# The last FFN's layer norm: the second token tile's mean and variance from bn_stats of two column halves

## The chip, the cores and the metric

The kernel runs on one core of a Trainium2 chip. The metric is the device time of one execution in microseconds (us). A core has five engines that run their own queues in order and signal each other by semaphores: TensorE (PE, matmuls; PEld is its weight load), VectorE (DVE), ScalarE (ACT), GpSimd (POOL) and SyncE (SP, which only issues DMAs here).

## The reference, cut to what matters

Three transformer-like layers on 256 tokens of width 1024, float32 throughout. The change concerns one place: the layer norm between the second attention layer's output projection and the last FFN.

```python
def layer_norm(x, g, b):
    xf = x.astype(jnp.float32)
    mu = xf.mean(-1, keepdims=True)
    var = jnp.square(xf - mu).mean(-1, keepdims=True)
    return ((xf - mu) * lax.rsqrt(var + LN_EPS) * g + b).astype(x.dtype)

def second_block(...):
...
        mix = jnp.concatenate([o_main, o_mem], axis=-1) @ w_out
        x = layer_norm(ALPHA * x + mix, ln1_g[layer], ln1_b[layer])
        ffn = conv_ffn(x, ffn_w_in[layer], ffn_conv_w[layer], ffn_conv_b[layer], ffn_w_out[layer])
        x = layer_norm(ALPHA * x + ffn, ln2_g[layer], ln2_b[layer])
```

## The kernel before

The 256 tokens are two tiles of 128 (t = 0 and 1), one token a partition. All weights come as a stream of blocks of 128x1024 float32 through a ring. Each block is split by ScalarE into a high part (`wh`, L470) and by VectorE into the rest (`wl`, L910), and each product is made of three matmuls: high by high, low by high, high by low. The order of the work is written out by hand for each engine; nothing is scheduled by a planner. `split_h` and `split_l` count blocks split, `used` counts blocks that TensorE is done with.

The norms are called n0 to n5. n4 is the one that this case is about (nm == "n4" in the code). Ahead of it TensorE multiplies the attention output by the last eight blocks of the output projection (`rows`, and for blocks 6 and 7 `last_rows`), adding into four PSUM banks of 512 columns: `ysum0` holds the first token tile, `ysum1` the second, each as two column halves n = 0 and 1. `last_rows` finishes the first tile first. For the second tile it takes block 6 for both halves, then block 7 for both halves; the semaphore "half" is raised when block 7 has filled the tile's first half, `used` when all is done. Each group of three matmuls is a `row_tile` step (L1673, L1674, L1675).

Then TensorE runs 12 warm-up matmuls on zeros (L1748), turns the normalised tiles by matmuls with the identity (`turn_x`, L1713: 8 for each tile, four wait for each 512 columns), and starts the FFN (`two_stationary`, L1615 and L1616). Meanwhile the norm is made by the others:

- VectorE, `norm_sum`: z = alpha * x_tok + ysum with a running sum beside it (L974). The first tile in one step of 1024 columns, then -mean (L980). The second tile in two steps of 512 columns, then -mean from both sums (L982). After these it normalises the first tile (two steps of 512 columns, L1032), then the second.
- ScalarE, `norm_var`: square of z - mean with a sum beside it, 1024 columns, for each tile once its mean is there (L490).
- GpSimd, `rstd`: var / D + eps (L374), then the power -0.5 (L376), on 128x1 for each tile once its variance is there.
- ScalarE (`norm_high`, L503 and L506) and VectorE (`norm_x`, L938 and L924) read the turned tiles out of PSUM with gain and shift as high and low part, `xh` and `xl`, on which the FFN's matmuls wait.

`st` holds the statistics: sums in columns 0 to 2, -mean in 4 and 5, the variance sums in 6 and 7, rstd in 10 and 11. Two steps of VectorE of which the second reads what the first wrote are tied by a semaphore of its own (`chain.link`).

Of the kernel before, what the change touches and what calls it, by code (L numbers as in the profile page):

```python
# [21 lines left out]
ALU = mybir.AluOpType  # L22
# [3 lines left out]
P = 128  # L26
T = 256
NT = T // P
D = 1024
KT = D // P  # L30
# [31 lines left out]
B_ROWS1 = B_QK + 2 * PAIRS2 + 2  # L62
# [33 lines left out]
def slot_of(b):  # L96
    if b in EXTRA:
        return EXTRA[b]
    return (b - sum(e < b for e in EXTRA)) % RING
# [56 lines left out]
def build_program(nc, a):  # L156
    ctx = ExitStack()
    with ctx:
        def sb(name, shape, dt=F32):
            return ctx.enter_context(nc.sbuf_tensor("sb_" + name, shape, dt))  # L160
# [15 lines left out]
        x_tok = sb("x_tok", [P, NT, D])  # L176
        z = sb("z", [P, NT, D])
        bm = sb("bm", [P, 2, KT])
        bmh = sb("bmh", [P, 2, KT])
        st = sb("st", [P, 16])  # L180
        xh = sb("xh", [P, KT, T], F32R)
        xl = sb("xl", [P, KT, T], F32R)
        gb = sb("gb", [P, 2, D])
# [77 lines left out]
        S = {}  # L261
# [19 lines left out]
        def norm_wait(engine, nm, what, count):  # L281
            before = norms.index(nm) - first_norm.get(what, 0)
            engine.wait_ge(S[nm, what], before * per_norm[what] + count)
# [77 lines left out]
        def _(pool):  # L361
# [9 lines left out]
            def rstd(nm, t, eps):  # L371

                norm_wait(pool, nm, "var", t + 1)
                chain.link(pool.tensor_scalar(st[:, 8 + t:9 + t], st[:, 6 + t:7 + t], 1.0 / D, eps,  # L374
                                              ALU.mult, ALU.add))
                pool.tensor_tensor(st[:, 10 + t:11 + t], st[:, 8 + t:9 + t], half[:, :],  # L376
                                   ALU.pow).then_inc(S[nm, "rstd"], 1)

# [85 lines left out]
        def _(act):  # L464
# [18 lines left out]

            def norm_var(nm, centred, soon=None):

                for t in range(NT):
                    norm_wait(act, nm, "mean" if centred else "sum", t + 1)
                    if t:
                        norm_wait(act, nm, "var", t)
                    act.activation(sq[:, :], z[:, t, :], ACT.Square,  # L490
                                   bias=st[:, 4 + t:5 + t] if centred else 0.0,
                                   accum_out=st[:, 6 + t:7 + t]).then_inc(S[nm, "var"], 1)
                    if t == 0 and soon is not None:
                        refill(0, soon)
# [408 lines left out]
        def _(dve):  # L903
# [64 lines left out]
            def norm_sum(nm, last_block, alpha, centred, x_from, fill=(), soon=None):  # L968

                fill = list(fill)  # L970
                if x_from:
                    norm_wait(dve, x_from, "x", 2)
                def add_up(t, cols, total):
                    return dve.scalar_tensor_tensor(out=z[:, t, cols], in0=x_tok[:, t, cols], scalar=alpha,  # L974
                                                    in1=ysum[t][:, cols], op0=ALU.mult, op1=ALU.add,
                                                    accum_out=st[:, total:total + 1])

                def mean(t, parts):
                    if parts == 1:
                        ins = dve.tensor_scalar(st[:, 4 + t:5 + t], st[:, t:t + 1], -1.0 / D, None, ALU.mult)  # L980
                    else:
                        ins = dve.tensor_scalar(st[:, 4 + t:5 + t], st[:, t:t + 1], st[:, 2:3], -1.0 / D,  # L982
                                                ALU.add, ALU.mult)
                    ins.then_inc(S[nm, "mean"], 1)

                def gained_last(t):
                    dve.wait_ge(final_rows, 1)
                    norm_wait(dve, nm, "mean", t + 1)
                    dve.scalar_tensor_tensor(out=x_tok[:, t, :], in0=z[:, t, :], scalar=st[:, 4 + t:5 + t],
                                             in1=two_banks[0][:, :], op0=ALU.add, op1=ALU.mult  # L990
                                             ).then_inc(S[nm, "off"], 1)

                norm_wait(dve, nm, "half", 1)
                ins = add_up(0, slice(0, D), 0)
                if centred:
                    chain.link(ins)
                    mean(0, 1)
                else:
                    ins.then_inc(S[nm, "sum"], 1)
                if nm == "n5":  # L1000
                    gained_last(0)
                norm_wait(dve, nm, "half", 2)
                chain.link(add_up(1, slice(0, D // 2), 2))
                dve.wait_ge(used, last_block + 1)
                ins = add_up(1, slice(D // 2, D), 1)
                if centred:
                    chain.link(ins)
                    mean(1, 2)
                else:
                    ins.then_inc(S[nm, "sum"], 1)  # L1010
                if nm == "n5":

                    def shifted_last(t, cols):
                        norm_wait(dve, nm, "off", t + 1)
                        norm_wait(dve, nm, "rstd", t + 1)
                        dve.wait_ge(final_rows, 2)
                        return dve.scalar_tensor_tensor(out=x_tok[:, t, cols], in0=x_tok[:, t, cols],
                                                        scalar=st[:, 10 + t:11 + t], in1=two_banks[1][:, cols],
                                                        op0=ALU.mult, op1=ALU.add)

                    shifted_last(0, slice(0, D)).then_inc(S[nm, "z"], 2)
                    gained_last(1)
                    for n in range(2):
                        shifted_last(1, slice(n * 512, (n + 1) * 512)).then_inc(S[nm, "z"], 1)
                    return
                for t in range(NT):
                    norm_wait(dve, nm, "rstd", t + 1)
                    norm_wait(dve, nm, "mean" if centred else "sum", t + 1)
                    for n in range(2):
                        part = z[:, t, n * 512:(n + 1) * 512]  # L1030
                        if centred:
                            dve.tensor_scalar(part, part, st[:, 4 + t:5 + t], st[:, 10 + t:11 + t],  # L1032
                                              ALU.add, ALU.mult).then_inc(S[nm, "z"], 1)
                        else:
                            dve.tensor_scalar(part, part, st[:, 10 + t:11 + t], None,
                                              ALU.mult).then_inc(S[nm, "z"], 1)
                    if t == 0 and soon is not None:
                        refill(0, soon)
                    if t == NT - 1:
                        for b in fill:  # L1040
                            refill(0, b)
# [550 lines left out]
        def _(pe):  # L1592
# [69 lines left out]
                    norm_wait(pe, nm, "xl", k + 1)  # L1662
                return wait

            def row_tile(slot, th, tl, t, start, stop, bank7_read=None, bank_full=None):

                for n in range(2):
                    out = bank[4 + 2 * t + n][:, :]
                    if bank7_read is not None and t == n == 1:
                        pe.wait_ge(*bank7_read)  # L1670
                    hw = wh[slot][:, 4 * n:4 * n + 4, :].rearrange("p k c -> p (k c)")
                    lw = wl[slot][:, 4 * n:4 * n + 4, :].rearrange("p k c -> p (k c)")
                    pe.matmul(out, th[:, t * P:(t + 1) * P], hw, start=start, stop=False)  # L1673
                    pe.matmul(out, th[:, t * P:(t + 1) * P], lw, start=False, stop=False)  # L1674
                    last = pe.matmul(out, tl[:, t * P:(t + 1) * P], hw, start=False, stop=stop)  # L1675
                    if bank_full is not None and n == 0:
                        last.then_inc(bank_full, 1)
                return last
# [7 lines left out]
            def last_rows(b, first, second, half, first_made=(), second_made=()):  # L1686

                ready(b + 1)
                for made in first_made:
                    pe.wait_ge(*made)  # L1690
                row_tile(slot_of(b), *first, 0, False, False)
                ready(b + 2)
                for made in second_made:
                    pe.wait_ge(*made)
                row_tile(slot_of(b + 1), *second, 0, False, True).then_inc(half, 1)
                row_tile(slot_of(b), *first, 1, False, False).then_inc(used, 1)
                row_tile(slot_of(b + 1), *second, 1, False, True, bank_full=half).then_inc(used, 1)

            def ready(b):
                pe.wait_ge(split_l, b)  # L1700
# [613 lines left out]
```

## Time and profile before

| what | us |
|---|---|
| median of 3 runs | 942.29 |
| lowest and highest run | 941.96, 943.36 |
| the profiled execution | 942.16 |
| its span, first to last instruction | 940.2 |
| TensorE busy | 924.0 (98% of the span) |
| VectorE busy | 664.8 (71%) |
| ScalarE busy | 532.0 (57%) |
| GpSimd busy | 64.2 (7%) |

Times in the trace are from the start of the span. L12 is line 12 of the kernel. The norm n4 lies from about 742 to 756 us. Matmuls are pipelined: one of 512 columns is shown with 0.39 us while the next starts 0.23 us after it.

### The profile page before, as it was taken

To read this page: it belongs to the slowest core of one execution; us is meant where nothing else is said; L and a number is where in the kernel's file an instruction comes from. 1 tells how busy PE (TensorE), PEld (TensorE's weight loads), DVE (VectorE), ACT (ScalarE), POOL (GpSimd) and SP (SyncE) were. 2 spreads that over 40 slices of the span, in tenths; PEclk is the share of its full clock that TensorE was granted. 3 is DMA by queue.
4 is the path that set the end of the run, shared out by engine and by line. 5 is a ranking of instruction groups with operands and counts; after the bars stand their busy time and mean duration, and the time that the engine had idled before them with its cause. 6 is when DMAs were issued, how large, how long until landed. Compare 5 with 4: busy or idle time off the path is not lost.

```text
span 940.2 us, 19705 instructions
## 1 busy us (share of the span) xinstructions
PE 924.0 (98%) x7030; PEld 843.8 (90%) x7030; DVE 664.8 (71%) x1287; ACT 532.0 (57%) x978; POOL 64.2 (7%) x116
## 2 busy tenths in 40 slices
PE   8999999999999999999999999999999999999996
PEld 6899999999999998667999999998988799999995
DVE  7666666566767887886877566668677887766656
ACT  6545555554544667764755455566665565555554
POOL 1000000000000002640000000001000100000000
PEclk9999999999999999999999999999999999999998
DMA  8655555556665675325367655665654555765551
GB/s 271 194 184 187 186 178 175 181 184 228 193 199 185 242 235 186 119 63 169 140 207 223 202 194 185 191 197 175 201 183 157 184 156 183 236 193 193 183 174 45
DMA packets 48379, 173.02 MB, mean 184 GB/s; under 512 B 6047, under 2 KB 6495, under 8 KB 48204
## 3 DMA queue, kind: packets, MB, share of 16 engines
q1 hardware_dynamic: 44876, 159.78, 52.0%
q0 software_dynamic: 3456, 12.61, 4.5%
q8 instruction: 30, 0.49, 0.2%
q14 instruction: 17, 0.14, 0.0%
HBM read 171.29 MB, written 1.07 MB: 183 GB/s over the span
## 4 chain that ended last, share of the span: by engine, by line
PE 94%; DVE 2%; ACT 2%; issue 1%; DMA 1%; DVEq 0%; SPq 0%; POOL 0%; POOLq 0%; ACTq 0%
PE banks L1603 19%; PE banks L1604 18%; PE banks L1602 18%; PE ysum L1673 7%; PE ysum L1675 6%; PE ysum L1674 6%; PE banks L1724 2%; PE ysum L1731 1%; PE ysum L1738 1%; PE ysum L1770 1%; PE ysum L1776 1%; PE ysum L1773 1%; PE ysum L1602 1%; PE ysum L1603 1%; PE ysum L1604 1%
## 5 line engine op out<-in xcount | busy, mean ns | idle before, releaser
L1603 PE MATMUL banks<-sb_xl,sb_wh 128*128 128x256 f32 x1360 | 378.0, 278 | 0.0
L1604 PE MATMUL banks<-sb_xh,sb_wl 128*128 128x256 f32 x1360 | 375.9, 276 | 0.0
L1602 PE MATMUL banks<-sb_xh,sb_wh 128*128 128x256 f32 x1332 | 370.5, 278 | 0.0
L910 DVE TENSOR_TENSOR sb_wl<-sb_raw,sb_wh 128x1024 fp32r<-128x1024 f32 x196 | 239.5, 1224 | 110.4 <-ACT sb_wh L470 109.0
L470 ACT ACTIVATE sb_wh<-sb_raw 128x1024 fp32r<-128x1024 f32 x196 | 205.9, 1056 | 90.0 <-PE banks L1604 39.3
L1604 PEld LDWEIGHTS banks<-sb_xh,sb_wl 128*128 128x128 f32 x1360 | 255.6, 188 | 0.0
L1603 PEld LDWEIGHTS banks<-sb_xl,sb_wh 128*128 128x128 f32 x1360 | 255.5, 188 | 0.0
L1602 PEld LDWEIGHTS banks<-sb_xh,sb_wh 128*128 128x128 f32 x1332 | 250.1, 188 | 4.9 <-issue 2.7
L910 DVE TENSOR_TENSOR sb_wl<-sb_gates,sb_wh 128x1024 fp32r<-128x1024 f32 x63 | 76.8, 1219 | 8.0 <-ACT sb_wh L470 7.9
L1673 PE MATMUL ysum<-sb_wh,sb_mh 128*128 128x512 f32 x208 | 81.3, 391 | 0.1
L1674 PE MATMUL ysum<-sb_wl,sb_mh 128*128 128x512 f32 x208 | 81.1, 390 | 0.0
L1675 PE MATMUL ysum<-sb_wh,sb_ml 128*128 128x512 f32 x208 | 81.1, 390 | 0.0
L470 ACT ACTIVATE sb_wh<-sb_gates 128x1024 fp32r<-128x1024 f32 x63 | 66.4, 1054 | 4.5 <-PE ysum L1654 1.8
L796 ACT ACTIVATE sb_t_a<-banks,sb_convf 128x256 f32<-128x256 f32 x44 | 24.9, 566 | 73.4 <-PE banks L1604 70.4
L515 ACT ACTIVATE sb_pr<-sb_sc,sb_mx 128x128 f32<-128x128 f32 x80 | 35.4, 445 | 25.0 <-DVE sb_mx L1070 25.0
L1493 DVE SCALAR_TENSOR_TENSOR sb_t_a<-banks,sb_convf,sb_t_a 128x255 f32<-128x255 f32 x44 | 21.2, 482 | 39.7 <-ACT sb_t_a L796 39.7
L910 DVE TENSOR_TENSOR sb_wl<-sb_t_dg,sb_wh 128x1024 fp32r<-128x1024 f32 x32 | 39.2, 1224 | 11.1 <-ACT sb_wh L470 11.1
L1675 PEld LDWEIGHTS ysum<-sb_wh,sb_ml 128*128 128x128 f32 x208 | 39.0, 188 | 8.3
L1673 PEld LDWEIGHTS ysum<-sb_wh,sb_mh 128*128 128x128 f32 x208 | 39.0, 188 | 8.0 <-issue 0.8
L1674 PEld LDWEIGHTS ysum<-sb_wl,sb_mh 128*128 128x128 f32 x208 | 39.0, 188 | 7.1
L470 ACT ACTIVATE sb_wh<-sb_t_dg 128x1024 fp32r<-128x1024 f32 x32 | 34.0, 1062 | 12.3 <-PE banks L1604 6.2
L806 ACT ACTIVATE sb_mh<-sb_t_c 128x256 fp32r<-128x256 f32 x44 | 18.0, 409 | 31.2 <-PE ysum L1675 31.0
(309 smaller groups left out, 1513.6 us busy)
## 6 DMA issues: line engine op xcount, KB each, us to landing
sb_raw<-in_stream SPq DMA_DIRECT2D x201, 512.0 KB, 4.0
sb_gates<-in_stream SPq DMA_DIRECT2D x66, 512.0 KB, 3.3
sb_t_dg<-in_stream SPq DMA_DIRECT2D x33, 512.0 KB, 4.3
sb_bias<-rel_rows POOLq DMA_DIRECT2D x12, 384.0 KB, 3.9
sb_bias<-in_alibi POOLq DMA_DIRECT2D x8, 256.0 KB, 3.2
sb_gb<-in_ln_g POOLq DMA_DIRECT2D x4, 512.0 KB, 4.7
sb_gb<-in_ln_b POOLq DMA_DIRECT2D x4, 512.0 KB, 6.8
sb_x_tok<-in_x SPq DMA_DIRECT2D x2, 512.0 KB, 3.8
```

The source lines that it names most:

```text
L470: act.activation(wh[slot_of(b) if slot is None else slot][:, :, :], raw[home_of(b)][:, :, :], ACT.Copy).then_inc(split_h, 1)
L515: act.activation(to[:, branch, h, cols], src, ACT.Exp, bias=mx[:, c:c + 1], scale=-1.0, accum_out=den[:, c:c + 1]).then_inc(S[ph, "exp"], 1)
L796: act.activation(t_a[:, :], bank[2 * c][:, 0:T], ACT.Identity, bias=convf[:, layer, bass.ds(i, 1), 3], scale=convf[:, layer, bass.ds(i, 1), 2]
L910: dve.tensor_tensor(wl[slot][:, :, :], raw[home_of(b)][:, :, :], wh[slot][:, :, :].bitcast(F32), ALU.subtract).then_inc(split_l, 1)
L1493: cf.link(dve.scalar_tensor_tensor(out=t_a[:, 1:T], in0=bank[2 * c][:, 0:T - 1], scalar=convf[:, layer, bass.ds(i, 1), 1], in1=t_a[:, 1:T] ...
L1602: pe.matmul(out, wh[slot][:, k, :], mov_h(k), start=k == 0, stop=False)
L1603: pe.matmul(out, wh[slot][:, k, :], mov_l(k), start=False, stop=False)
L1604: last = pe.matmul(out, wl[slot][:, k, :], mov_h(k), start=False, stop=k == KT - 1)
L1673: pe.matmul(out, th[:, t * P:(t + 1) * P], hw, start=start, stop=False)
L1674: pe.matmul(out, th[:, t * P:(t + 1) * P], lw, start=False, stop=False)
L1675: last = pe.matmul(out, tl[:, t * P:(t + 1) * P], hw, start=False, stop=stop)
L1724: last = pe.matmul(outs[h][:, cols], q[r, t * P:(t + 1) * P], k[r, 0:lead + (t + 1) * P], start=True, stop=True)
```

## The change

For the second tile of n4, VectorE no longer sums beside the addition. It adds a column half, takes its moments (count, mean, variance) by bn_stats, does so for the other half, and joins the two by bn_aggr into the new tile `moments` (mean in column 0, variance in column 1). ScalarE's square of that tile is gone. GpSimd reads the variance from `moments`, and the normalisation subtracts the mean from there. VectorE raises the semaphore "var" itself for the second tile, once the first tile's has been raised. In `last_rows` ahead of n4, the second tile's column half 0 is finished with both blocks before half 1 is begun. The other norms, and `last_rows` for them, are as before.

```diff
+        pieces, moments = sb("pieces", [P, 12]), sb("moments", [P, 2])
...
             def rstd(nm, t, eps):
 
                 norm_wait(pool, nm, "var", t + 1)
-                chain.link(pool.tensor_scalar(st[:, 8 + t:9 + t], st[:, 6 + t:7 + t], 1.0 / D, eps,
-                                              ALU.mult, ALU.add))
+                var, share = st[:, 6 + t:7 + t], 1.0 / D
+                if nm == "n4" and t:
+                    var, share = moments[:, 1:2], 1.0
+                chain.link(pool.tensor_scalar(st[:, 8 + t:9 + t], var, share, eps, ALU.mult, ALU.add))
...
             def norm_var(nm, centred, soon=None):
 
-                for t in range(NT):
+                for t in range(1 if nm == "n4" else NT):
...
                 norm_wait(dve, nm, "half", 2)
-                chain.link(add_up(1, slice(0, D // 2), 2))
-                dve.wait_ge(used, last_block + 1)
-                ins = add_up(1, slice(D // 2, D), 1)
-                if centred:
+                if nm == "n4":
+                    for n in range(2):
+                        cols = slice(n * D // 2, (n + 1) * D // 2)
+                        if n:
+                            dve.wait_ge(used, last_block + 1)
+                        chain.link(dve.scalar_tensor_tensor(out=z[:, 1, cols], in0=x_tok[:, 1, cols], scalar=alpha,
+                                                            in1=ysum[1][:, cols], op0=ALU.mult, op1=ALU.add))
+                        chain.link(dve.bn_stats(pieces[:, 6 * n:6 * n + 6], z[:, 1, cols]))
+                    norm_wait(dve, nm, "mean", 1)
+                    dve.bn_aggr(moments[:, :], pieces[:, :]).then_inc(S[nm, "mean"], 1)
+                    norm_wait(dve, nm, "mean", 2)
+                    norm_wait(dve, nm, "var", 1)
+                    dve.sem_inc(S[nm, "var"], 1)
...
-                        if centred:
+                        if nm == "n4" and t:
+                            dve.tensor_scalar(part, part, moments[:, 0:1], st[:, 10 + t:11 + t],
+                                              ALU.subtract, ALU.mult).then_inc(S[nm, "z"], 1)
+                        elif centred:
...
-                row_tile(slot_of(b), *first, 1, False, False).then_inc(used, 1)
-                row_tile(slot_of(b + 1), *second, 1, False, True, bank_full=half).then_inc(used, 1)
+                if b == B_ROWS1 + KT - 2:
+                    row_tile(slot_of(b), *first, 1, False, False, halves=(0,))
+                    row_tile(slot_of(b + 1), *second, 1, False, True, halves=(0,)).then_inc(half, 1)
+                    row_tile(slot_of(b), *first, 1, False, False, halves=(1,)).then_inc(used, 1)
+                    row_tile(slot_of(b + 1), *second, 1, False, True, halves=(1,)).then_inc(used, 1)
```

How the queues differ. On TensorE, from the end of block 6 in the second tile's first half (`wh0` and `wl0` are block 6, `wh1` and `wl1` block 7), before:

```order
L1675 MATMUL ysum1<-sb_wh0,sb_mixl 128x512
L1673 MATMUL ysum1<-sb_wh0,sb_mixh 128x512
L1674 MATMUL ysum1<-sb_wl0,sb_mixh 128x512
L1675 MATMUL ysum1<-sb_wh0,sb_mixl 128x512
L1673 MATMUL ysum1<-sb_wh1,sb_mixh 128x512
L1674 MATMUL ysum1<-sb_wl1,sb_mixh 128x512
L1675 MATMUL ysum1<-sb_wh1,sb_mixl 128x512
```

and from the same place in the changed kernel:

```order
L1697 MATMUL ysum1<-sb_wh0,sb_mixl 128x512
L1695 MATMUL ysum1<-sb_wh1,sb_mixh 128x512
L1696 MATMUL ysum1<-sb_wl1,sb_mixh 128x512
L1697 MATMUL ysum1<-sb_wh1,sb_mixl 128x512
L1695 MATMUL ysum1<-sb_wh0,sb_mixh 128x512
L1696 MATMUL ysum1<-sb_wl0,sb_mixh 128x512
L1697 MATMUL ysum1<-sb_wh0,sb_mixl 128x512
```

Block 7 for half 0 and block 6 for half 1 have changed places; block 7 for half 1 comes last in both. On VectorE, from the first tile's addition to the second tile's normalisation, before:

```order
L974 SCALAR_TENSOR_TENSOR sb_z,sb_st<-sb_x_tok,ysum0 128x1024
L980 TENSOR_SCALAR sb_st<-sb_st 128x1
L974 SCALAR_TENSOR_TENSOR sb_z,sb_st<-sb_x_tok,ysum1 128x512 x2
L982 TENSOR_SCALAR sb_st<-sb_st 128x1
L1032 TENSOR_SCALAR sb_z<-sb_z,sb_st 128x512 x4
```

and in the changed kernel:

```order
L977 SCALAR_TENSOR_TENSOR sb_z,sb_st<-sb_x_tok,ysum0 128x1024
L983 TENSOR_SCALAR sb_st<-sb_st 128x1
L1011 SCALAR_TENSOR_TENSOR sb_z<-sb_x_tok,ysum1 128x512
L1013 BN_STATS sb_pieces<-sb_z 128x6
L1011 SCALAR_TENSOR_TENSOR sb_z<-sb_x_tok,ysum1 128x512
L1013 BN_STATS sb_pieces<-sb_z 128x6
L1015 BN_AGGR sb_moments<-sb_pieces 128x2
L1054 TENSOR_SCALAR sb_z<-sb_z,sb_st 128x512 x2
L1051 TENSOR_SCALAR sb_z<-sb_z,sb_moments,sb_st 128x512 x2
```

The first tile's two normalisations (of the four of L1032 before, L1054 now) stand behind the mean of the second tile before, and behind its whole moments now.

## Rows read from the trace of the kernel before

**Rows 1.** Windows: us, busy us (instructions) of each engine, granted clock, DMA share, GB/s.

```profile
745.00:756.00 11.00, 10.53 (x77) 8.37 (x77) 9.12 (x24) 7.38 (x15) 1.49 (x4) 1.00 0.20 80
756.00:860.00 104.00, 104.00 (x775) 98.42 (x775) 73.33 (x98) 57.76 (x80) 1.13 (x2) 1.00 0.63 198
```

**Rows 2.** The chain of waits through n4: start us, us, what.

```profile
744.81 0.69 DVE sb_z L974 x2
...
745.56 0.71 DVE sb_z L974 x2
746.29 0.23 DVE sb_st L982
746.54 1.25 ACT sb_pr L490 x2
...
747.87 0.20 POOL sb_st L374
...
748.15 0.56 POOL sb_st L376
748.73 0.56 DVE sb_z L1032
749.34 1.11 PE ysum L1713 x8
```

**Rows 3.** Timeline of TensorE: start us, us, what, [idle before, releaser].

```profile
743.69 0.39 PE L1675 MATMUL ysum<-sb_wh,sb_mixl 128*128 128x512 f32 x1
...
745.30 2.76 PE L1748 MATMUL banks<-sb_zeros 128*128 128x512 bf16 x12
747.90 1.04 PE L1713 MATMUL ysum<-sb_ident,sb_z 128*128 128x128 f32 x8
```

**Rows 4.** Timeline of VectorE in n4.

```profile
744.09 0.15 DVE L980 TENSOR_SCALAR sb_st<-sb_st 128x1 f32<-128x1 f32 x1
...
746.48 1.00 DVE L1032 TENSOR_SCALAR sb_z<-sb_z,sb_st 128x512 f32<-128x512 f32 x2
```

**Rows 5.** Timeline of ScalarE behind n4.

```profile
754.32 1.11 ACT L470 ACTIVATE sb_wh<-sb_t_dg 128x1024 fp32r<-128x1024 f32 x1
```

**Rows 6.** Groups of VectorE by form: count, busy us, mean ns, idle before.

```profile
L974 DVE SCALAR_TENSOR_TENSOR sb_z<-sb_x_tok,ysum 128x512 f32<-128x512 f32 x10 | 6.9, 688 | 2.8 <-PE ysum L1675 2.5
...
L1032 DVE TENSOR_SCALAR sb_z<-sb_z,sb_st 128x512 f32<-128x512 f32 x12 | 6.0, 543 | 2.7 <-POOL sb_st L376 2.7
...
L1280 DVE TENSOR_REDUCE sb_mx<-banks 128x2 f32<-128x512 f32 x8 | 5.1, 682 | 0.5 <-PE banks L1972 0.5
...
L982 DVE TENSOR_SCALAR sb_st<-sb_st 128x1 f32<-128x1 f32 x4 | 0.9, 215 | 0.1
```

**Rows 7.** Timeline of VectorE, then of GpSimd, in the norm n3.

```profile
640.52 1.22 DVE L910 TENSOR_TENSOR sb_wl<-sb_gates,sb_wh 128x1024 fp32r<-128x1024 f32 x1
642.45 1.00 DVE L1032 TENSOR_SCALAR sb_z<-sb_z,sb_st 128x512 f32<-128x512 f32 x2 [0.72 <-POOL sb_st L376]
...
640.98 0.80 POOL L374 TENSOR_SCALAR sb_st<-sb_st 128x1 f32<-128x1 f32 x1 [1.42 <-ACT sb_pr L490]
```

**Rows 8.** GpSimd's multiplies (ns min/median/max), one of them, and VectorE's steps beside it.

```profile
L437 POOL TENSOR_SCALAR sb_pr<-sb_pr,sb_rg x12: 597/916/1672, 370.6 to 407.8; 128x128 f32<-128x128 f32 x6, 128x256 f32<-128x256 f32 x6
...
387.99 0.71 POOL L437 TENSOR_SCALAR sb_pr<-sb_pr,sb_rg 128x128 f32<-128x128 f32 x1 [1.78 <-DVE sb_rg L1396]
...
388.28 0.56 DVE L1078 TENSOR_SCALAR sb_pr<-sb_pr,sb_rg 128x128 f32<-128x128 f32 x2
```

**Rows 9.** Windows of TensorE alone at the end: us, busy, granted clock, DMA.

```profile
932.00:934.40 2.40, 0.02 (x1) 1.00 0.00 0
934.40:940.00 5.60, 0.00 (x0) 0.50 0.48 187
```

**Rows 10.** Groups of TensorE by name of the moving operand.

```profile
L1603 PE MATMUL banks<-sb_xl,sb_wh 128*128 128x256 f32 x1360 | 378.0, 278 | 0.0
...
L1603 PE MATMUL banks<-sb_mixl,sb_wh 128*128 128x256 f32 x128 | 35.6, 278 | 0.0
```

More of the change, by code:

```diff
@@ L1002, in norm_sum @@
                 norm_wait(dve, nm, "half", 2)
-                chain.link(add_up(1, slice(0, D // 2), 2))
-                dve.wait_ge(used, last_block + 1)
-                ins = add_up(1, slice(D // 2, D), 1)
-                if centred:
+                if nm == "n4":
[11 more added lines that the diff above has]
+                    dve.sem_inc(S[nm, "var"], 1)
+                else:
+                    chain.link(add_up(1, slice(0, D // 2), 2))
+                    dve.wait_ge(used, last_block + 1)
+                    ins = add_up(1, slice(D // 2, D), 1)
+                if nm == "n4":
+                    pass
+                elif centred:
                     chain.link(ins)
@@ L1030, in norm_sum @@
                         part = z[:, t, n * 512:(n + 1) * 512]
-                        if centred:
+                        if nm == "n4" and t:
+                            dve.tensor_scalar(part, part, moments[:, 0:1], st[:, 10 + t:11 + t],
+                                              ALU.subtract, ALU.mult).then_inc(S[nm, "z"], 1)
+                        elif centred:
                             dve.tensor_scalar(part, part, st[:, 4 + t:5 + t], st[:, 10 + t:11 + t],
@@ L1663, in x_ready, with row_tile @@
                 return wait
-            def row_tile(slot, th, tl, t, start, stop, bank7_read=None, bank_full=None):
-                for n in range(2):
+            def row_tile(slot, th, tl, t, start, stop, bank7_read=None, bank_full=None, halves=(0, 1)):
+                for n in halves:
                     out = bank[4 + 2 * t + n][:, :]
@@ L1695, in last_rows @@
                 row_tile(slot_of(b + 1), *second, 0, False, True).then_inc(half, 1)
-                row_tile(slot_of(b), *first, 1, False, False).then_inc(used, 1)
-                row_tile(slot_of(b + 1), *second, 1, False, True, bank_full=half).then_inc(used, 1)
+                if b == B_ROWS1 + KT - 2:
[3 more added lines that the diff above has]
+                    row_tile(slot_of(b + 1), *second, 1, False, True, halves=(1,)).then_inc(used, 1)
+                else:
+                    row_tile(slot_of(b), *first, 1, False, False).then_inc(used, 1)
+                    row_tile(slot_of(b + 1), *second, 1, False, True, bank_full=half).then_inc(used, 1)
             def ready(b):
```

## The prediction

> **What bounds the kernel now.** I read the windows first, then the chain of waits, then the timelines of the engines in the stretch that the diff touches. In the windows the reader sees a TensorE that is busy for all of 756 to 860 us and for only 10.53 of the 11 us from 745 to 756 [rows 1]. So TensorE's queue is the bound almost everywhere, and what is lost lies at the seams between stages. The changed place is one of them: the last layer norm ahead of the FFN, where TensorE has nothing to multiply until the norm is done.
>
> The chain shows what ends last there [rows 2]. VectorE sums the second token tile in two halves (744.81, 745.56), makes the mean (746.29), ScalarE squares the tile (746.54, 1.25 us with its accumulator), GpSimd makes 1/sqrt in two steps (747.87 and 748.15), VectorE normalises (748.73) and TensorE turns the tile (749.34). TensorE is not idle all of that time: twelve warm-up matmuls run from 745.30 for 2.76 us, the turns of the first tile from 747.90 for 1.04 us [rows 3]. They end at 748.94, and the second tile's turns, at 749.34 [rows 2], follow an idle 0.40 us. Behind them everything hangs on the turned tile, and TensorE is full after 756. So what counts is one number: the start of the second tile's normalisation, 748.73 now. Each tenth of a microsecond there is a tenth at the end, down to a start of about 748.3, from which the first tile's turns would be the bound.
>
> **Part 1, the last two rows in column halves.** The same 12 matmuls run in another order, so TensorE loses nothing. The first column half of the second tile is ready when the matmul of 743.69 would have ended, 744.08, where now it is three matmuls later and VectorE starts at 744.81. VectorE itself is free only at 744.24 (the first tile's mean, 744.09 + 0.15) [rows 4]; with the 0.04 to 0.06 us that lie between dependent steps in the chain (746.29 - 745.56 - 0.69 = 0.04; 745.56 - 744.81 - 0.69 = 0.06 [rows 2]; I take 0.05) the first half's sum starts at 744.29, 0.52 us earlier. The release of the first row's weight slot comes three matmuls (0.69 us) later. Who waits for it is ScalarE's split into that slot, which starts at 754.32 behind the norm's own work [rows 5]: ten microseconds of cover, cost nothing.
>
> **Part 2, moments on VectorE.** Gone are the mean step (0.22 us) and ScalarE's square of the second tile with its two hand-overs. Added are two passes of bn_stats over 512 columns and one bn_aggr over 12 numbers, and no row shows either. For bn_stats the nearest row is a reduction of 512 columns, 0.68 us; the sum of 512 columns takes 0.69 [rows 6]. From below it is bounded by 0.54, the normalisation of 512 columns, from above by two passes of the reduction, 1.36. I take 0.68, since it is a reduction over as many columns. For bn_aggr the bounds are 0.15 (a step on one number [rows 4]) and the 0.54 of a 512-column step; I take 0.21, the mean step with two operands [rows 6].
> The sums: first half 744.29 to 744.98; bn_stats 745.03 to 745.71; second half 745.76 to 746.45 (TensorE has filled it long before, the warm-up begins at 745.30 [rows 3]); bn_stats 746.50 to 747.18; bn_aggr 747.23 to 747.44. GpSimd's turn came at 747.79 before (746.54 + 1.25), so the statistic is there 0.35 us earlier.
>
> **Part 3, what is now queued behind the moments.** This takes most of that back. The first tile's normalisation stood at 746.48, in the shadow of ScalarE's square [rows 4]. In VectorE's queue it stands behind the wait for the moments, so it starts at 747.49. TensorE's turns of the first tile then start at about 748.1 instead of 747.90 and end near 749.0; still ahead of the second tile's data. But the pair of normalisations now lies in the same time as GpSimd's rstd of the second tile, and both want the same operands' memory:
>
> If they do not touch each other, GpSimd starts at 747.52 (0.08 after the signal, as 747.79 to 747.87), its second step 0.28 later, the end 0.58 after that: 748.38. VectorE is free at 747.49 + 2 x 0.46 = 748.41 (two in 1.00 us, one in 0.54 [rows 4, 6], so one starts 0.46 after the other). Second tile at 748.41, gain 0.32.
> In the norm before (n3) they did touch. There VectorE's subtraction of two SBUF tensors ran from 640.52 to 641.74, and GpSimd's step on a single number, 0.20 us in the chain at 747.87 [rows 2], took 0.80 and ended at 641.78, the moment VectorE was through [rows 7]. The normalisation is another form, with one tensor input; the nearest overlap is in the attention, where GpSimd's multiply of 128x128 took 0.71 instead of its shortest 0.60 with two such VectorE steps inside it [rows 8]. So it is held a little, not for the whole. I take: GpSimd's first step held to the end of the first normalisation (748.03), done 0.04 later, the second step 0.09 after that at 748.16, and the second tile at 748.74 if it is not held again: 0.01 late. If the second step is held by the second normalisation too, until 748.49, and then needs its 0.56, the tile starts at 749.08: 0.35 late. The middle of the two is 0.18 late.
>
> [...]
>
> **Sum.** From the first half's sum to the normalisation the second tile's path takes 3.92 us now (744.81 to 748.73) and would take 4.62 (744.29 to 748.91), begun 0.52 earlier: +0.18 us against the profiled execution's 942.16 (span 940.2 and 1.96 around it), 942.34. That execution lies 0.13 under the median of 942.29, so for a median I say 942.4. ScalarE gets 1.34 us free, and nobody waits for it: its next work hangs on the turned tile.
>
> **The rivals.**
> No contact: 748.41, a gain of 0.32, and up to 0.28 more if bn_stats is as short as 0.54 (0.40 is the most that TensorE's wait can give). 941.8 to 942.0. For it: the 0.71 us step. Against it: the 0.80.
> Held for both normalisations: they end at 748.49, and from such an end to the next normalisation the norm before took 0.71 us (641.74 to 642.45 [rows 7]). Second tile at 749.20, +0.47, so 942.6 to 942.8. For it: the 0.80 us step.
> Slow moments: bn_stats in two passes, 0.68 us more each, +1.36 on the forecast: 943.7 to 943.9, and 944.1 if the hold is whole as well.
> [...]
> The program does something else as well: 56 bytes of new tiles push every later SBUF tile up by 96 bytes. If a matmul's or a DMA's speed hung on the address, it would show in hundreds of microseconds of work, on either side; one in a hundred of 924 us is 9 us. Against it: the moving operand in xl and the one in mixl lie at unlike addresses and take 278 ns both [rows 10].
>
> **How the numbers follow.** Forecast (held in part) 0.50; no contact 0.20; held for both 0.18; slow moments 0.07; clock 0.01; addresses 0.04, half to each side. All but the last two, and the worst of the slow moments, lie within 0.2% of 942.29, that is 940.4 to 944.2, about what a measurement of this kernel can tell from no change. Faster 0.02, same 0.94, slower 0.04. The range: from no contact with a short bn_stats, 941.6, to held for both with bn_stats a half longer, 943.4; the runs of before span 941.96 to 943.36 by themselves, so no narrower.
>
> **What would show it.** bn_stats near 0.68 us and bn_aggr near 0.21; the moments at 747.4; the first normalisation behind them, near 747.5, and not at 746.5; GpSimd's step on one number longer than 0.20 us; second tile between 748.4 and 749.2; the rest of the trace shifted by as much. I am wrong if bn_stats takes over 1 us, if the waits between VectorE's steps are far from 0.05 us, or if some stage far from this norm changes its length.

## The result: 20 us slower, and nothing in the norm explains it

| | us |
|---|---|
| before, median of 5 runs | 942.43 (941.96 to 944.41) |
| changed, median of 5 runs | 962.96 (962.21 to 963.75) |
| ratio, with its 95% interval | 1.0219 (1.0208 to 1.0231) |
| the profiled execution of the changed kernel, its span | 963.75, 961.7 |

The forecast of 942.4 with its range of 941.6 to 943.4 missed by twenty microseconds. The question is where they lie. The head of the profile page of the changed kernel, with the groups of matmuls further down (name, shape, count, busy us, mean ns, idle us):

```profile
span 961.7 us, 19699 instructions
...
PE 946.0 (98%) x7025; PEld 861.2 (90%) x7030; DVE 666.8 (69%) x1287; ACT 530.6 (55%) x976; POOL 64.4 (7%) x116
...
L1625 PE MATMUL banks<-sb_xl,sb_wh 128*128 128x256 f32 x1360 | 382.2, 281 | 0.0
L1626 PE MATMUL banks<-sb_xh,sb_wl 128*128 128x256 f32 x1360 | 379.2, 279 | 0.0
L1624 PE MATMUL banks<-sb_xh,sb_wh 128*128 128x256 f32 x1332 | 374.7, 281 | 0.0
...
L1695 PE MATMUL ysum<-sb_wh,sb_mh 128*128 128x512 f32 x208 | 82.5, 397 | 0.1
```

TensorE was busy for 924.0 us of 940.2 before and is for 946.0 of 961.7 now: 22 us more, the whole loss. It is not idle longer, it works longer, with the same number of weight loads (7030) and the same granted clock (0.997 as a mean in both). The group of 1360 on `xl` stands at 281 ns where it had 278 [rows 10], the 512-column one at 397, where the kernel before has 391:

```profile
L1673 PE MATMUL ysum<-sb_wh,sb_mh 128*128 128x512 f32 x208 | 81.3, 391 | 0.1
```

Three ns more in the mean look like nothing; but matmuls overlap, and what counts is the time from one's start to the next's. The timeline of TensorE in the middle of the first stage, before and then changed (start us, shown duration, line):

```profile
101.95 0.28 PE L1603 MATMUL banks<-sb_xl,sb_wh 128*128 128x256 f32 x1
102.07 0.28 PE L1604 MATMUL banks<-sb_xh,sb_wl 128*128 128x256 f32 x1
102.18 0.28 PE L1602 MATMUL banks<-sb_xh,sb_wh 128*128 128x256 f32 x1
102.29 0.28 PE L1603 MATMUL banks<-sb_xl,sb_wh 128*128 128x256 f32 x1
102.41 0.28 PE L1604 MATMUL banks<-sb_xh,sb_wl 128*128 128x256 f32 x1
102.52 0.28 PE L1602 MATMUL banks<-sb_xh,sb_wh 128*128 128x256 f32 x1
102.63 0.28 PE L1603 MATMUL banks<-sb_xl,sb_wh 128*128 128x256 f32 x1
```

```profile
101.80 0.28 PE L1625 MATMUL banks<-sb_xl,sb_wh 128*128 128x256 f32 x1
...
102.15 0.28 PE L1625 MATMUL banks<-sb_xl,sb_wh 128*128 128x256 f32 x1
...
102.50 0.28 PE L1625 MATMUL banks<-sb_xl,sb_wh 128*128 128x256 f32 x1
```

Six matmuls take 0.68 us before (101.95 to 102.63), 113 ns each, and 0.70 us now (101.80 to 102.50), 117 ns each. Windows show the same without a ruler: how many matmuls fit into the same 60 us of a TensorE that is 100% busy (the x behind the busy time), before and changed:

```profile
60.00:120.00 60.00, 60.00 (x527) 1.00 0.57 178
...
540.00:600.00 60.00, 60.00 (x447) 1.00 0.58 189
820.00:880.00 60.00, 60.00 (x436) 1.00 0.59 192
```

```profile
60.00:120.00 60.00, 60.00 (x513) 1.00 0.56 182
...
540.00:600.00 60.00, 60.00 (x420) 1.00 0.57 190
820.00:880.00 60.00, 60.00 (x431) 1.00 0.61 199
```

In 60 to 120 us the work is the same products of 256 columns, and 14 of 527 no longer fit, more than 600 us ahead of the norm that was edited. (The later windows mix kinds of work that the loss has moved, so only the sign counts there.) The granted clock is 1.00 and the DMA share about the same, so it is neither. Worked out from all records of the trace, as the mean time from a matmul's start to the next one's:

| product, columns | count | before, ns | changed, ns | together, us |
|---|---|---|---|---|
| xh, xl by the ring `wh`, `wl`, 256 | 4192 | 113.7 | 117.1 | 14.2 |
| ring by `mh`, `ml`, 512 | 620 | 227.4 to 227.9 | 233.8 to 234.3 | 4.0 |
| mix pieces by the ring, 256 | 374 | 113.4 | 117.0 | 1.3 |
| ring by `mixh`, `mixl`, `xh`, `xl` into `ysum`, 512 | about 330 | | | 1.4 |
| transposes (`ident` by `pr`), 128 | 116 | 108.6 | 108.5 | 0 |

That makes 20.9 of the 21.5 us of span. The products of x, h and the mix pieces with the ring are slow, all over the kernel; the transposes are not. (The first operand of a row is the moving one, the second is loaded as weights.)

### The profile page after: what moved, and what is told of

Its sections match the earlier page's. It is cut to its first block, busy times and chain, and to the rows that moved or that the text cites. A ratio compares the mean times of both kernels' runs of the same rounds, so it can differ in the third digit from the quotient of the medians.

```text
span 961.7 us, 19699 instructions
## 1 busy us (share of the span) xinstructions
PE 946.0 (98%) x7025; PEld 861.2 (90%) x7030; DVE 666.8 (69%) x1287; ACT 530.6 (55%) x976; POOL 64.4 (7%) x116
## 4 chain that ended last, share of the span: by engine, by line
PE 94%; DVE 2%; ACT 2%; DMA 1%; issue 1%; DVEq 0%; SPq 0%; POOLq 0%; POOL 0%; ACTq 0%
PE banks L1625 19%; PE banks L1624 19%; PE banks L1626 18%; PE ysum L1695 7%; PE ysum L1696 7%; PE ysum L1697 7%; PE banks L1752 2%; PE ysum L1759 1%; PE ysum L1766 1%; PE ysum L1798 1%; PE ysum L1804 1%; PE ysum L1801 1%; PE ysum L1624 1%; PE ysum L1625 1%; PE ysum L1626 1%; DMA sb_raw<-in_stream 1%
## 5 line engine op out<-in xcount | busy, mean ns | idle before, releaser
L1625 PE MATMUL banks<-sb_xl,sb_wh 128*128 128x256 f32 x1360 | 382.2, 281 | 0.0
L1624 PE MATMUL banks<-sb_xh,sb_wh 128*128 128x256 f32 x1332 | 374.7, 281 | 0.0
L913 DVE TENSOR_TENSOR sb_wl<-sb_raw,sb_wh 128x1024 fp32r<-128x1024 f32 x196 | 239.5, 1224 | 117.8 <-ACT sb_wh L473 116.7
```

What stands on the lines that cost most here:

```text
L913: dve.tensor_tensor(wl[slot][:, :, :], raw[home_of(b)][:, :, :], wh[slot][:, :, :].bitcast(F32), ALU.subtract).then_inc(split_l, 1)
L1624: pe.matmul(out, wh[slot][:, k, :], mov_h(k), start=k == 0, stop=False)
L1625: pe.matmul(out, wh[slot][:, k, :], mov_l(k), start=False, stop=False)
```

## What the addresses were

The diff also did something that it does not say: `pieces` (48 bytes a partition) and `moments` (8 bytes) are allocated right behind `st`. So `xh`, `xl`, the mix pieces, `mh`, `ml` and all that is allocated later lie higher, by 96 bytes as the prediction has it, while the ring (`wh`, `wl`), allocated ahead of them, stays. The runs bear out the 96: with 96 unused bytes in that place (`pad96`, below) the kernel before takes 963.31 us and has 513 matmuls in 60 to 120 us, the changed kernel 962.96 and 513; with 32, 64 and 128 bytes it is 967.88, 974.09 and 965.28 us and 507, 502 and 509 matmuls; with 56 nothing was run. In the kernel before, worked out from the sizes of the tiles in the order in which the kernel allocates them (bytes of a partition above the start of `wh0`, and modulo 256):

| tile | bytes above `wh0` | mod 256 |
|---|---|---|
| ring: `wh0`, `wl0` and the other slots | 0, 12288 | 0 |
| `xh`, `xl` | 41152, 49344 | 192 |
| `mixh`, `mixl` | 65728, 82624 | 192 |
| `mh` | 140800 | 0 |

Below, distance means the place of `xh` less that of the ring, modulo 256: 192 before, and 32 in the changed kernel. One line of the kernel bears on such places already: the extra slots of the ring are cut out of the tiles `mixh` and `mixl` from column `SLOT_SHIFT` = 80 on, and 192 + 320 bytes is 0 modulo 256, the place of the ring.

## The experiments

Theory: the time of a matmul of split operands hangs on the places of its two operands in SBUF. Rivals: the norm's new instructions themselves do it; or the clash is with the tiles of another engine or of the DMAs.

### The change with its new tiles allocated last; and the kernel before with 96 unused bytes

The first kernel is the changed one, with the allocation moved behind that of every other tile; the second is the kernel before, with an unused tile in the place of the new ones.

```diff
         st = sb("st", [P, 16])
-        pieces, moments = sb("pieces", [P, 12]), sb("moments", [P, 2])
...
+        pieces, moments = sb("pieces", [P, 12]), sb("moments", [P, 2])
```

> The changed kernel with its two new tiles (pieces, moments) allocated behind all others, so that every other tile has the address it has in the kernel before. Theory A (the 20 us are the addresses: the fp32r matmuls of 256 columns follow each other 113 ns apart in the kernel before and 117 ns apart in the changed one): the pitch is 113 again and the time is that of the kernel before plus what the norm itself costs, between -0.4 and +0.5 us, 942.0 to 942.9. Theory B (the 20 us are in the change's own instructions, in their order or their count in the queues): 962 to 964, pitch 117.

```diff
         st = sb("st", [P, 16])
+        gap = sb("gap", [P, 24])
```

> The kernel before with one unused tile of 96 bytes behind st, nothing else: every later tile lies 96 bytes higher, as in the changed kernel. Theory A: 962 to 964 us, pitch 117 ns. Theory B: 942.4, pitch 113.

| kernel | median us | ratio to before |
|---|---|---|
| the change, new tiles last (11 runs) | 942.47 (941.55 to 943.32) | 1.0001 (0.9992 to 1.001) |
| before, 96 unused bytes (4 runs) | 963.31 (962.93 to 963.56) | 1.0225 (1.0209 to 1.024) |

Before, on the same chip: 942.31 (15 runs). The two together settle it: the whole edit of the norm without the shift costs nothing that can be measured, and the shift without the edit costs all 20 us. The groups of TensorE with the tiles last are those of before again:

```profile
L1625 PE MATMUL banks<-sb_xl,sb_wh 128*128 128x256 f32 x1360 | 378.0, 278 | 0.0
...
L1695 PE MATMUL ysum<-sb_wh,sb_mh 128*128 128x512 f32 x208 | 81.3, 391 | 0.1
```

### Other widths of the unused tile

The same edit with 8, 16, 32 and 64 columns (32, 64, 128, 256 bytes), and once with 16 columns ahead of every tile (`all_pad64`). From here on each kernel ran once: `pad32` and `pad64` beside the 15 runs of before above, the others beside one run of before that gave 942.1 to 943.8. The differences read from these are 18 us and more, or none.

> The kernel before with an unused tile of 64 bytes behind st. If theory A holds and what counts is the start within 64 bytes (the later tiles start at multiples of 64 in the kernel before, 32 beside one in the changed kernel): 942 to 943. If what counts is the start within 128 bytes or more, or the distance to the tiles ahead of st (weights' ring, raw blocks): another time, 950 to 965. Theory B: 942.4.

> The kernel before with an unused tile of 32 bytes behind st. Theory A with the start within 64 bytes: as the changed kernel, 962 to 964. Theory A with a longer period: between 942 and 965, unlike pad96. Theory B: 942.4.

> The kernel before with 128 unused bytes behind st. With 32, 64 and 96 bytes the times were 967.88, 974.09 and 963.31. Both theories (A1 distance, A2 start): 942 to 943 if the pattern repeats after 128 bytes, else slower; the pitch of the matmuls of xh against the ring tells it, 113 or 116 to 120 ns.

> The kernel before with 256 unused bytes behind st. 942 to 943 if the pattern repeats after 256 bytes (or 128), else slower.

> The kernel before with a 64-byte tile ahead of ALL others, so that every tile lies 64 bytes higher and no distance between two tiles changes (with the same 64 bytes behind st, the ring of weights staying where it is, the time was 974.09). Theory A1 (what counts is the distance between a matmul's two operands in SBUF, its moving tensor and its weights): 942 to 943. Theory A2 (what counts is where each of them starts by itself): clearly slower, up to 974, unless half of it is undone by the ring's own move.

| bytes put in | distance | us | matmuls in 60:120 | mean ns of `wh` by `mh` |
|---|---|---|---|---|
| 0 | 192 | 942.3 | 527 | 391 |
| 32 | 224 | 967.88 | 507 | 395 |
| 64 | 0 | 974.09 | 502 | 397 |
| 96 | 32 | 963.31 | 513 | 397 |
| 128 | 64 | 965.28 | 509 | 395 |
| 256 | 192 | 942.71 | 528 | 391 |
| 64 ahead of all | 192 | 942.25 | 527 | 391 |

60 us divided by the count is the time from start to start: 113.9 ns at 527, 117.0 at 513, 119.5 at 502. A shift of 256 bytes costs nothing, and a shift of everything costs nothing. (At 64 bytes the time was expected at 965 at most and is 974.09: nothing here says how slow a bad distance is.) So it is no address by itself that is bad, nor the amount of memory used: it is a difference of places, modulo 256.

### Which tiles: x alone, the ring alone, the raw weights alone

In `x_down64` the small tile `bm` (64 bytes) is allocated behind `xl` instead of ahead of `xh`, so that of the large tiles only `xh` and `xl` move (with the small `bmh` and `st`). In `ring_up64` 16 columns are put ahead of the ring and 48 behind it, so only the ring moves modulo 256; in `raw_up64` likewise around the raw tiles that the DMAs write and ScalarE and VectorE read to split them.

```diff
-        bm = sb("bm", [P, 2, KT])
...
         xl = sb("xl", [P, KT, T], F32R)
+        bm = sb("bm", [P, 2, KT])
```

```diff
         raw = [sb(f"raw{n}", [P, KT, P]) for n in range(RING)]
+        gap0 = sb("gap0", [P, 16])
         wh = [sb(f"wh{n}", [P, KT, P], F32R) for n in range(RING)]
         wl = [sb(f"wl{n}", [P, KT, P], F32R) for n in range(RING)]
+        gap1 = sb("gap1", [P, 48])
```

```diff
+        gap0 = sb("gap0", [P, 16])
         raw = [sb(f"raw{n}", [P, KT, P]) for n in range(RING)]
+        gap1 = sb("gap1", [P, 48])
```

> The kernel before with bm (64 bytes) allocated behind xl instead of ahead of xh: xh and xl lie 64 bytes lower, all other large tiles where they were. If the 20 us come by xh and xl against the ring of weights (the most frequent matmuls): the pitch of those goes from 113 to 116 or more and the time by 15 to 30 us, while the FFN's second products (mh and ml as weights, 227 ns apart) keep their 227. If they come by tiles behind xl (gates, mixh, mh as targets of DMA or operands): 942 to 944.

> The kernel before; only the ring of w1 weights (sb_wh, sb_wl) lies 64 bytes higher, every other tile keeps its address modulo 256, so the x pieces' distance to the ring goes from 192 to 128, and that of the ring to the stationary h pieces of the second product from 0 to 64. Distance between moving tensor and weights: the 128x256 products on x at 117 to 119 ns a start instead of 113, the 128x512 ones at about 229 to 232; 960 to 968 us. If what matters is the x pieces against tiles of other engines (raw rows, activations' outputs): 113 ns, 942 to 944 us.

> The kernel before; only the raw weight tiles, which DMA writes and VectorE and ScalarE read, lie 64 bytes higher, everything else keeps its address modulo 256. Distance between moving tensor and weights: nothing changes, 113 ns a start and 942 to 944 us. A clash of TensorE's reads with the other engines' or DMA's places: 955 us or more.

| what moves | distance | us | matmuls in 60:120 |
|---|---|---|---|
| `xh`, `xl` only, 64 down | 128 | 963.60 | 507 |
| ring only, 64 up | 128 | 968.57 | 505 |
| raw only, 64 up | 192 | 942.57 | 527 |

Groups of TensorE with x alone moved, with the ring alone moved, and with the raw tiles alone moved:

```profile
L1603 PE MATMUL banks<-sb_xl,sb_wh 128*128 128x256 f32 x1360 | 384.6, 283 | 0.0
...
L1673 PE MATMUL ysum<-sb_wh,sb_mh 128*128 128x512 f32 x208 | 81.3, 391 | 0.0
```

```profile
L1605 PE MATMUL banks<-sb_xl,sb_wh 128*128 128x256 f32 x1360 | 384.5, 283 | 0.0
...
L1605 PE MATMUL banks<-sb_mixl,sb_wh 128*128 128x256 f32 x128 | 36.3, 283 | 0.0
```

```profile
L1605 PE MATMUL banks<-sb_xl,sb_wh 128*128 128x256 f32 x1360 | 377.9, 278 | 0.0
...
L1605 PE MATMUL banks<-sb_mixl,sb_wh 128*128 128x256 f32 x128 | 35.6, 278 | 0.0
```

With x alone moved the products on x are slow (283 ns shown, 118.5 to 118.7 from start to start) and those of 512 columns by `mh`, which read no x, stay at 391. The 4192 matmuls on x at about 4.9 ns more make 21 us; the run lies 21 us above the 942.3 of before and 20 above the single run beside it. With the ring alone moved, x stands where it stood and is as slow (118.3 to 118.9), and the mix pieces, which are fast when x alone moves (113.4), are slow too (118.6): 128 of distance again. With the raw tiles moved the time stays, so it is not the DMAs' writes or the splitters' reads of them.

ScalarE and VectorE also write the split blocks into the ring while TensorE reads x, and the place of these writes moves with the ring. The traces settle that rival. In the changed kernel 105 of the matmuls on x by the ring have no instruction of ScalarE, VectorE or GpSimd from 0.1 us before them to 0.1 us behind them, and they take 116.7 ns; the 80 such matmuls of the kernel before take 113.3, and the 135 at distance 0 take 120.0. So the matmuls are slow with those three engines silent. What is left are TensorE's own operands, the moving one and the one that is loaded as weights.

### How wide is the good place?

`xh` and `xl` are cut out of one tile with 64 spare columns, from column 56, 60, 4, 62, 2 (distances 160, 176, 208, 184, 200); for 96 from column 40.

```diff
-        xh = sb("xh", [P, KT, T], F32R)
-        xl = sb("xl", [P, KT, T], F32R)
+        x_both = sb("x", [P, 2 * KT * T + 64], F32R)
+        xh, xl = [x_both[:, 56 + n * KT * T:56 + (n + 1) * KT * T].rearrange("p (k t) -> p k t", k=KT)
+                  for n in range(2)]
```

> The kernel before with xh and xl 32 bytes lower against the ring of weights and every other tile where it is modulo 256 bytes. Distance is the start of the moving tensor less the start of the weights, modulo 256: 192 in the kernel before (pitch 113 ns, 942), 160 here. Measured so far for these matmuls: 224 gives 118, 0 gives 120, 32 gives 117, 64 gives 118, 128 gives 118. Theory N (192 is a narrow place in which the two reads never meet): 160 is slow like the others, pitch 116 to 119, 960 to 968. Theory W (the fast place is a range that begins below 192): pitch 113, 942.

> [...] Theory N with steps of 32: 192 and 176 differ, pitch 115 to 119. Theory W: 113 or less, 942 or a little below; a pitch near 108 (that of the warm-up matmuls, 216 ns for 512 columns) would mean that the kernel before meets too, and the time would be near 925.

> As x_176 on the other side, distance 208. If the pitch rises evenly from 192 to 224: 115 to 116 and 951 to 956. If it is a step: 113 and 942, or 118 and 966.

> The kernel before; only the x pieces are moved, to a distance of 96 bytes (modulo 256) from the ring, not tried so far. Distance between moving tensor and weights: 116 to 119 ns a start, 960 to 966 us. If 96 is a second good place: 113 ns and 942 to 944 us; a place that is better than 192 would show under 113 ns and under 942 us.

> The kernel before; only the x pieces are moved, to a distance of 184 bytes (modulo 256) from the ring, 8 bytes short of the 192 of the kernel before. If 192 is a narrow place: 115 to 118 ns a start, 950 to 965 us, since 176 gave 118 and 966 us. If the good place spans some bytes: 113 ns, 942 us. If the best lies beside 192: below 113 ns and below 942 us.

> As the kernel before it, on the other side: the x pieces at a distance of 200. If 192 is a narrow place: 115 to 119 ns a start, 950 to 965 us, since 208 gave 119 and 965 us. If the good place spans some bytes: 113 ns, 942 us; below both if the best lies beside 192.

| distance | us | matmuls in 60:120 |
|---|---|---|
| 96 | 969.08 | 502 |
| 160 | 960.45 | 508 |
| 176 | 965.96 | 504 |
| 184 | 969.46 | 502 |
| 192 (before) | 942.3 | 527 |
| 200 | 970.46 | 502 |
| 208 | 965.45 | 504 |

Of twelve distances tried (these, and 0, 32, 64, 128, 224 above) one is fast, and 8 bytes to either side of it are as bad as anywhere. Cut into 440 groups of nine matmuls in a row, those on x by the ring are under 115 ns in 407 groups of the kernel before; in the kernels at the other eleven distances 6 groups are at one (`pad128`) and none at the ten others. Two cautions. 184 and 200 are also the only distances that are no multiple of 16 bytes, and no run moved both operands by 8, so these two rows do not tell a missed distance from a start of x that is slow by itself. And 96, 184 and 200 came out 3 to 6 us above the ranges that were expected for them, with no theory of how slow a bad place is. None is faster than 192, so no version here beats the kernel before. By the eight distances that are multiples of 32, a new tile keeps the fast place only when what it puts in comes out at 0 modulo 256.

### The norm by itself

What the edit does in the norm is read where the addresses are good, in the kernel with the new tiles last. Its timeline of VectorE, GpSimd and TensorE through n4:

```profile
744.14 0.15 DVE L983 TENSOR_SCALAR sb_st<-sb_st 128x1 f32<-128x1 f32 x1
744.21 0.68 DVE L1011 SCALAR_TENSOR_TENSOR sb_z<-sb_x_tok,ysum 128x512 f32<-128x512 f32 x1
744.92 0.69 DVE L1013 BATCH_NORM_STATS2 sb_pieces<-sb_z 128x6 f32<-128x512 f32 x1
745.65 0.69 DVE L1011 SCALAR_TENSOR_TENSOR sb_z<-sb_x_tok,ysum 128x512 f32<-128x512 f32 x1
746.37 0.69 DVE L1013 BATCH_NORM_STATS2 sb_pieces<-sb_z 128x6 f32<-128x512 f32 x1
747.10 0.21 DVE L1015 BATCH_NORM_AGGREGATE sb_moments<-sb_pieces 128x2 f32<-128x12 f32 x1
747.56 1.00 DVE L1054 TENSOR_SCALAR sb_z<-sb_z,sb_st 128x512 f32<-128x512 f32 x2 [0.25 <-DVEq L1018]
748.63 1.00 DVE L1051 TENSOR_SCALAR sb_z<-sb_z,sb_moments,sb_st 128x512 f32<-128x512 f32 x2
...
747.48 0.19 POOL L378 TENSOR_SCALAR sb_st<-sb_moments 128x1 f32<-128x1 f32 x1 [0.98 <-DVEq L1018]
747.76 0.84 POOL L379 TENSOR_TENSOR sb_st<-sb_st,sb_half 128x1 f32<-128x1 f32 x1
...
745.35 2.76 PE L1776 MATMUL banks<-sb_zeros 128*128 128x512 bf16 x12
748.16 2.19 PE L1741 MATMUL ysum<-sb_ident,sb_z 128*128 128x128 f32 x16
750.42 0.36 PE L1637 MATMUL banks<-sb_xh,sb_mixh 128*128 128x256 f32 x1
```

and the same first matmul of the FFN before:

```profile
750.52 0.36 PE L1615 MATMUL banks<-sb_xh,sb_mixh 128*128 128x256 f32 x1
```

From the warm-up's start to that matmul it was 5.22 us (745.30 [rows 3] to 750.52) and is 5.07 (745.35 to 750.42): the edit gains 0.15 us. The 16 turns stand in one row without idle time: the 0.40 us ahead of the second tile's turns is gone. What ends last now is the first tile. Its normalisation, queued behind the moments, starts at 747.56 instead of 746.48 [rows 4], and the turns start 2.81 us after the warm-up's start (745.35 to 748.16) where it was 2.60 (745.30 to 747.90 [rows 3]): 0.21 us of waiting that was not there before. Each of these figures is from one trace.

The last experiment puts the order of the last two rows back, with all else as here:

```diff
-                if b == B_ROWS1 + KT - 2:
-                    row_tile(slot_of(b), *first, 1, False, False, halves=(0,))
...
-                else:
-                    row_tile(slot_of(b), *first, 1, False, False).then_inc(used, 1)
-                    row_tile(slot_of(b + 1), *second, 1, False, True, bank_full=half).then_inc(used, 1)
+                row_tile(slot_of(b), *first, 1, False, False).then_inc(used, 1)
+                row_tile(slot_of(b + 1), *second, 1, False, True, bank_full=half).then_inc(used, 1)
```

> The changed kernel with its new tiles behind all others (942.47) and with the last two rows in their old order: only the moments are left of the change. My step for the reorder was 0.52 us: the second tile's first half would be summed 0.52 to 0.57 us later than with it (744.8 against 744.2), the second tile normalised as much later, and TensorE idle for that time ahead of the second tile's turns. The rival (the reorder brings nothing, since VectorE is busy anyway): the same times as with it. The total, 942.5 to 943.3, tells little.

It ran 942.78 us, which a single run can't tell from 942.3. The timelines of VectorE and TensorE can:

```profile
745.06 0.69 DVE L1011 SCALAR_TENSOR_TENSOR sb_z<-sb_x_tok,ysum 128x512 f32<-128x512 f32 x1 [0.57 <-PE ysum L1697]
...
748.42 1.00 DVE L1054 TENSOR_SCALAR sb_z<-sb_z,sb_st 128x512 f32<-128x512 f32 x2 [0.25 <-DVEq L1018]
749.49 1.00 DVE L1051 TENSOR_SCALAR sb_z<-sb_z,sb_moments,sb_st 128x512 f32<-128x512 f32 x2
...
745.55 2.76 PE L1770 MATMUL banks<-sb_zeros 128*128 128x512 bf16 x12
749.02 2.19 PE L1735 MATMUL ysum<-sb_ident,sb_z 128*128 128x128 f32 x16 [0.70 <-DVE sb_z L1054]
751.28 0.36 PE L1637 MATMUL banks<-sb_xh,sb_mixh 128*128 128x256 f32 x1
```

VectorE waits 0.57 us for the half, and TensorE idles 0.70 us for the first tile. From the warm-up to the FFN it is 5.73 us. So the reorder is worth 0.66 us (5.73 less 5.07), and the moments without it would cost 0.51 (5.73 less 5.22).

## Why the prediction was wrong, point by point

- **Part 1, the reorder: right, a little small.** The first half's sum began at 744.21, where 744.29 was said: it started while the mean of the first tile was still shown as running. The reorder was worth 0.66 us where 0.52 was said. No wait came at ScalarE's split, which started at 754.22 and not at 754.32.
- **Part 2, the prices: right.** bn_stats 0.69 us (0.68 said), bn_aggr 0.21 (0.21 said). The moments stood at 747.31 (747.10 + 0.21), 0.13 earlier than said.
- **Part 3, what is queued behind them: the mechanism right, two sizes off.** The wait between bn_aggr and the first normalisation was taken as 0.05 and is 0.25: the waits and the semaphore raised at L1018 stand between them. The GpSimd step on one number was not held (0.19 us): it had begun at 747.48, before VectorE's normalisation at 747.56. The second step was held, 0.84 us instead of 0.56. In sum the second tile's normalisation began at 748.63 and not at 748.91. Where +0.18 was forecast for the norm, -0.15 was measured up to the FFN, and both are below what a run can tell.

  Until when the step was held is open: it ended at 748.60, 0.56 us after 748.04, where the first normalisation gives way to the second, but also 0.04 after the pair was through (748.56), just as the step in n3 ended 0.04 after VectorE's (641.78, 641.74 [rows 7]). The prediction took "held a little" from rows 8 with "two such VectorE steps inside" GpSimd's multiply; in fact the multiply ended at 388.70 and the pair of steps at 388.84, and the multiply had begun first. (And 942.34 with 0.13 is 942.5, not 942.4.)

  The trace shows a hold in one direction, by the 0.84 us of a GpSimd step that began at 747.76, during a normalisation, where it had 0.56 before [rows 2]. It does not show the reverse: GpSimd's first step (747.48 to 747.67) was under way when VectorE's pair began at 747.56, and the pair took its 1.00 us as without it [rows 4]. What it is that holds the step, no run shows.
- **Addresses: the step that failed.** The prediction named the 96 bytes and priced them right by order ("one in a hundred of 924 us is 9 us"; it was 2.3 in a hundred), and gave them a chance of 0.04, half to each side. What dismissed them was one comparison: `xl` and `mixl` "lie at unlike addresses and take 278 ns both" [rows 10]. They lie at unlike addresses and at the same place modulo 256 (192 above the ring, both), by design or by luck. So rows 10 compared two pairs of the same distance, 192, and could say nothing on a shift of 96, which put the distance at 32 and took 3.4 ns more for each of 4192 matmuls. The distances were there to be worked out, from the tile sizes in the kernel. The same trace also held a pair at another distance: `wh` by `memh` (`memh` lies 192 above the ring, so 64), 256 columns wide as the products on x, ran at 117.9 ns from start to start in the kernel before, beside their 113.7, at the same clock. It would have been a reason for a chance above 0.04 and a range that reaches up, though no proof: with the same addresses it took 115.8 in the kernel with the new tiles last.
- **The sign was named.** The prediction said that it is wrong "if some stage far from this norm changes its length". The window from 60 to 120 us, with 513 matmuls instead of 527, is that sign.
- **The clock, given 0.01, stayed out:** the granted clock was 1.00 from 745 to 756 us in the changed kernel and in the one with the tiles last.
- **The forecast of "no change" for the edit itself was right** (ratio 1.0001 with the tiles last); the forecast for the kernel was wrong, because the kernel was more than the edit.

## What to carry to other kernels

A new tile is an edit of every address behind it: here 96 unused bytes took the kernel before from 942.31 to 963.31 us. Where TensorE is the bound, allocate what is new last, or list the places modulo 256 of moving operands and weights before and after, and time the old kernel with an unused tile of the same size if they differ. And when a rival is dismissed by one pair of rows, see first that the two differ in the thing at issue. For small tiles, price a moments path by what it puts in front of: here bn_stats cost what was estimated, and what ended last afterwards was the first tile's normalisation behind it.

## What the runs showed of the hardware

- A matmul of 256 columns on x by the ring takes 113.6 to 113.8 ns from start to start, in the mean of each trace, when the moving operand lies 192 bytes (modulo 256) above its weights, and 117.1 to 120.2 at eleven other distances. For 512 columns (ring by `mh`) it takes 227.5 at a distance of 0 and 232 to 234 with `mh` moved by 32, 64, 96 or 128; with the ring moved by 64 it is 227.8 to 231.1. Transposes of 128 columns do not change: `ident` by `pr` (108.5), whose two tiles moved together, and `ident` by `z` (109.1), whose distance the 96 bytes did change.
- The 8-byte neighbours of 192 are slow (969.46 us at 184, 970.46 at 200, one run each). The runs do not show why.
- The distance is not the whole of it. In the kernel before, at the same addresses, the first blocks ran slowly too, on the timeline of TensorE:

```profile
34.00 0.28 PE L1603 MATMUL banks<-sb_xl,sb_wh 128*128 128x256 f32 x1
...
34.35 0.28 PE L1603 MATMUL banks<-sb_xl,sb_wh 128*128 128x256 f32 x1
...
34.71 0.28 PE L1603 MATMUL banks<-sb_xl,sb_wh 128*128 128x256 f32 x1
...
35.06 0.28 PE L1603 MATMUL banks<-sb_xl,sb_wh 128*128 128x256 f32 x1
```

Nine matmuls in 1.06 us are 118 ns each, with the tiles that give 113 from 42 us on. With the raw tiles alone moved by 64 bytes the same blocks ran at 113.4, in the one run of that kernel. Nor does every pair go by its distance: `wh` by `xh`, 256 columns, takes 113.1 ns in 16 matmuls at 331 us and 118.4 in 16 at 657 us, at the same addresses, before the change; the second 16 write other PSUM banks, but that is not it, for they take 113 to 114 with the new tiles last and with 256 bytes put in, where no distance differs. So there are two rhythms, 113 and 118 ns. On x by the ring the distance of 192 is where the fast one was seen for long; it does not assure it. What puts a stretch into the slow one stays open.
